# Four seven-product units in every second up block, and VectorE's low parts one operation a slot

### Which function is being tuned?

```python
D_MODEL = 2048; SEQ = 256; D_FF = 5504

def swiglu(h, w_gate, w_up, w_down):
    return (jax.nn.silu(h @ w_gate) * (h @ w_up)) @ w_down

def reference(x, ...):
    h = rmsnorm(x, ffn1_norm[l])
    x = x + 0.5 * swiglu(h, ffn1_w_gate[l], ffn1_w_up[l], ffn1_w_down[l])
    ...                                   # mixer and cross attention
    h = rmsnorm(x, ffn2_norm[l])
    x = x + 0.5 * swiglu(h, ffn2_w_gate[l], ffn2_w_up[l], ffn2_w_down[l])
    return x
```

### What does the change do?

Every up block with an odd number takes a fourth unit (contraction tiles 6 and 7); its first plain slot has two tiles in place of four, on both sides, and the order on the gate side becomes unit, plain, unit, plain, unit, unit, plain. Those are blocks 1, 3 and 5 of the first half and 1 and 3 of the second, in both feed-forwards: ten blocks.

VectorE splits a loaded slot (raw or plain) with one operation that waits for both halves of `w_hi`, in place of two that wait for one half each; made slots keep two. In a raw slot the three tiles that are multiplied now stand side by side. Taking sums from the accumulators (`take_first`, `take_second`) becomes one operation for both token tiles in place of two. A fourth set of token sums (`hS`) is kept, buffers move, and a unit of a down block is loaded with two transfers in place of one.

```diff
-RAW_PARTS = ((0, 1), (2, 4))
+RAW_PARTS = ((1, 2), (2, 4))
...
-                    DUOS.append(Duo(f, True, h, b, min(4, tiles - 4 * b) * P, [0, 2, 4], [(6, 4), (10, 3), (13, 3)]))
+                    DUOS.append(Duo(f, True, h, b, min(4, tiles - 4 * b) * P, *(("upupup", [0, 2, 4], [(6, 4), (10, 3), (13, 3)]),
+                                                                                 ("upupuup", [0, 2, 4, 6], [(8, 2), (10, 3), (13, 3)]))[b % 2]))
...
-        H_SUMS, A_SUMS = 3, (4, 3)
+        H_SUMS, A_SUMS = 4, (4, 3)
...
-            def lo_parts(c, parts, width, unit=None):
-
-                for i, (k0, k1) in enumerate(parts):
-                    if unit is not None and i == 1:
-                        dve.wait_ge(ev("combined"), 2 * unit + 2)
+            def lo_whole(c, k0, k1, width):
+
+                dve.wait_ge(hi_done, 2 * c + 2)
+                v.tensor_tensor(piece(w_lo, c % RAW, k0, k1, width), piece(raw, c % RAW, k0, k1, width),
+                                piece(w_hi, c % SPLIT, k0, k1, width).bitcast(F32), ALU.subtract).then_inc(lo_done, 2)
+
+            def lo_raw(c, n, width):
+
+                dve.wait_ge(ev("combined"), 2 * n + 2)
+                lo_whole(c, 1, 4, width)
+
+            def lo_made(c, width):
+
+                for i, (k0, k1) in enumerate(MADE_PARTS):
                     dve.wait_ge(hi_done, 2 * c + i + 1)
                     v.tensor_tensor(piece(w_lo, c % RAW, k0, k1, width), piece(raw, c % RAW, k0, k1, width),
                                     piece(w_hi, c % SPLIT, k0, k1, width).bitcast(F32), ALU.subtract).then_inc(lo_done, 1)
...
-                for t in range(TT):
-                    if d.up:
-                        w = d.width
-                        dve.wait_ge(ev("parts_taken"), m + 1)
-                        v.tensor_tensor(gate[:, t, 0:w], acc[:, GB[d.f], t, 0:w], gate[:, t, 0:w], ALU.add).then_inc(ev("first_taken"), 1)
...
+                if d.up:
+                    w = d.width
+                    dve.wait_ge(ev("parts_taken"), m + 1)
+                    v.tensor_tensor(gate[:, :, 0:w], acc[:, GB[d.f], :, 0:w], gate[:, :, 0:w], ALU.add).then_inc(ev("first_taken"), TT)
```

More of the change, by code:

```diff
@@ L76, in piece @@
     return ap if width == w else ap.rearrange("p (k n) -> p k n", n=w)[:, :, 0:width]
-PLAIN_PARTS = {n: halves(n) for n in range(2, 5)}
-RAW_PARTS = ((0, 1), (2, 4))
+RAW_PARTS = ((1, 2), (2, 4))
 MADE_PARTS = ((0, 2), (2, 4))
@@ L91 @@
     width: int
+    order: str
     units: list
@@ L96, with steps, parts_at @@
     seconds: list = field(default_factory=list)
+    def steps(self):
+        return [(kind, self.order[:i].count(kind)) for i, kind in enumerate(self.order)]
+    def parts_at(self):
+        left = self.order[self.order.rindex("u"):].count("p")
+        return ("p", len(self.plains) - left + 1) if left > 1 else ("second", 0)
     def place(self, c):
-        for n in range(max(len(self.units), len(self.plains))):
-            if n < len(self.units):
+        for kind, n in self.steps():
+            if kind == "u":
                 self.raws.append(c)
                 c += 2
-            if n < len(self.plains):
+            else:
                 self.firsts.append(c)
@@ L176, in layer @@
         w_lo = nc.alloc_sbuf_tensor_at("w_lo", [P, RAW, 4 * NW], F32R, offset=ring)
-        level_mask = sb("level_mask", [P, LEVELS, P], U8)
-        causal = sb("causal", [P, SEQ])
+        late = -(-nc.sbuf_base // 64) * 64
+        sb("late_fence", [P, (2 * KB + late - nc.sbuf_base) // 4])
+        level_mask = nc.alloc_sbuf_tensor_at("level_mask", [P, LEVELS, P], U8, offset=late)
+        causal = nc.alloc_sbuf_tensor_at("causal", [P, SEQ], F32, offset=late + KB)
         slab_bytes = 106 * KB + 512
@@ L251, in layer @@
         xoT_lo = at("xoT_lo", A0 + 44, [P, XH, SEQ], F32R)
[L252 to L257, removed]
+        hS_hi = at("hS_hi", A0 + 48, [P, 4, 4, P], F32R)
+        hS_lo = at("hS_lo", A0 + 56, [P, 4, 4, P], F32R)
+        hS_sum = at("hS_sum", A0 + 56, [P, 4, 4, P])
+        aS_hi = at("aS_hi", A0 + 64, [P, 4, 3, P], F32R)
+        aS_los = [at(f"aS_lo{n}", A0 + 70 + 1.5 * n, [P, 3, P], F32R) for n in range(3)]
+        aS_los.append(nc.alloc_sbuf_tensor_at("aS_lo3", [P, 3, P], F32R, offset=late))
+        aS_sums = [at(f"aS_sum{n}", A0 + 70 + 1.5 * n, [P, 3, P]) for n in range(3)]
+        aS_sums.append(nc.alloc_sbuf_tensor_at("aS_sum3", [P, 3, P], F32, offset=late))
         actT_sum = at("actT_sum", A0 + 24, [P, FA, SEQ])
-        flat = [at("flat_0", A0 + 20, [P, 2, SEQ]), at("flat_1", A0 + 22, [P, 2, SEQ]), at("flat_2", A0 + 72, [P, 2, SEQ])]
+        flat = [at(f"flat_{n}", A0 + 16 + 2 * n, [P, 2, SEQ]) for n in range(4)]
         memk_nat = at("memk_nat", A0 + 48, [P, MT, XH * P])
@@ L334, in number_ffn @@
                 for b in range(1 - h, -(-tiles // 4)):
[L335 removed]
+                    DUOS.append(Duo(f, True, h, b, min(4, tiles - 4 * b) * P, *(("upupup", [0, 2, 4], [(6, 4), (10, 3), (13, 3)]),
+                                                                                 ("upupuup", [0, 2, 4, 6], [(8, 2), (10, 3), (13, 3)]))[b % 2]))
                 for j in range(DB // 2):
[L337 to L338 removed]
+                    DUOS.append(Duo(f, False, h, j, NW, *(("upupupup", [0, 2, 4, 6], [(8, 4), (12, 4), (16, 4), (20, 4)]),
+                                                          ("upupupp", [0, 2, 4], [(6, 4), (10, 3), (13, 3), (16, 3)]))[h]))
             LAST[f] = len(DUOS) - 1
@@ L396, in layer @@
             for r in duo.raws:
-                fetches[r], fetches[r + 1] = 2 if duo.up else 1, 0
+                fetches[r], fetches[r + 1] = 2, 0
         M = slots["mix"]
@@ L405, in layer, with freed @@
         PARTS = [small[:, 0, :], small[:, 1, :], tr[:, 1, :]]
-        H_SUMS, A_SUMS = 3, (4, 3)
+        H_SUMS, A_SUMS = 4, (4, 3)
+        short = [c for d in DUOS for slots_ in (d.firsts, d.seconds) for c, (_, tiles) in zip(slots_, d.plains) if tiles == 2]
+        def freed(c, i):
+            return 2 * (c - SPLIT) + (2 if c - SPLIT in short else i + 1)
         def unit_number(m, n):
@@ L482, in load_unit @@
                         sp.wait_ge(slot_used, 2 * (c - RAW + 1))
+                        tiles = raw[:, c % RAW, :].rearrange("p (k n) -> p k n", k=4)
                         if d.up:
[L484 to L487, removed]
-                        else:
-                            dst = raw[:, c % RAW, :].rearrange("p (k n) -> p k n", k=2)
-                            sp.dma_start(dst, rows_of(wd, f0 + k, 2, slice(2 * d.block * NW, 2 * (d.block + 1) * NW))).then_inc(loaded[c % RAW], 16)
+                            n0 = n1 = (f0 + 4 * d.block) * P
+                            k0, wl, wr = k, wg, wu
+                        else:
+                            n0, n1 = 2 * d.block * NW, (2 * d.block + 1) * NW
+                            k0, wl, wr = f0 + k, wd, wd
+                        sp.dma_start(tiles[:, 1:3, 0:d.width], rows_of(wl, k0, 2, slice(n0, n0 + d.width))).then_inc(loaded[c % RAW], 16)
+                        sp.dma_start(tiles[:, 0:4:3, 0:d.width], rows_of(wr, k0, 2, slice(n1, n1 + d.width))).then_inc(loaded[c % RAW], 16)
                     def load_plain(c, side, k, tiles):
@@ L498, in load_plain @@
                             load(c, 0, rows_of(wd, f0 + k, tiles, slice(j * NW, (j + 1) * NW)), tiles, NW)
-                    for n, (k, tiles) in enumerate(d.plains):
-                        if n < len(d.units):
+                    for kind, n in d.steps():
+                        if kind == "u":
                             load_unit(d.raws[n], d.units[n])
-                        load_plain(d.firsts[n], 0, k, tiles)
+                            continue
+                        load_plain(d.firsts[n], 0, *d.plains[n])
                         if f == 1 and d.half == 1 and not d.up and d.block == 0 and n == 2:
@@ L707, in hi @@
                     if c >= SPLIT:
-                        act.wait_ge(slot_used, 2 * (c - SPLIT) + i + 1)
+                        act.wait_ge(slot_used, freed(c, i))
                     nc.scalar.activation(piece(w_hi, c % SPLIT, k0, k1, width), piece(raw, c % RAW, k0, k1, width), ACT.Copy).then_inc(hi_done, 1)
@@ L779, in flat_x @@
                                              scale=gains[:, col["ffn2_norm"] + k:col["ffn2_norm"] + k + 1])
-                    if n % 2:
-                        turned_hi(hT_hi, 4 * (n // 2), groups["x_o"] + n // 2, 0, gain=col["ffn2_norm"])
+                    if n == 1:
+                        turned_hi(hT_hi, 0, groups["x_o"], 0, gain=col["ffn2_norm"])
                         hi(slots["w_o"] + 3, 0, 4, NW)
@@ L811, in turn_round_hi @@
                 if v < A_SUMS[d.half]:
-                    act.wait_ge(ev("sums_made"), sums_number(m, max(0, v - 2)))
-                    nc.scalar.activation(flat[v % 3][:].rearrange("p k t -> p (k t)"), tr[:, 0, :], ACT.Copy)
```

(90 more changed lines are left out.)

### What does the profiler show before the change?

One profiled execution on the slowest core, in us unless ns is written; L12 is line 12 of the kernel. 1 busy time (PEld: TensorE's weight loads), 2 busy tenths in 40 slices (PEclk: granted clock), 3 DMA queues, 4 the chain that ended last, 5 costly groups with the idle time before them and its releaser, 6 DMA issues.

```text
span 1886.0 us, 23078 instructions
## 1 busy us (share of the span) xinstructions
PE 1877.8 (100%) x8836; PEld 1576.7 (84%) x8836; DVE 1550.6 (82%) x1955; ACT 1078.0 (57%) x1437; POOL 96.5 (5%) x98
## 2 busy tenths in 40 slices
PE   9999999999999999999999999999999999999999
PEld 8888888888889888988888888888888888888987
DVE  6999998979999867655666774689999978899986
ACT  7665555555656547545476655656565554555553
POOL 0000000000000001312260000000000000000000
PEclk9999999999999999999999999999999999999999
DMA  9656565656556665555443554456656665655655
GB/s 337 223 196 200 187 221 181 228 194 201 180 184 219 212 226 156 168 179 179 136 155 112 202 190 144 156 179 200 201 181 205 217 221 174 208 194 184 198 191 171
DMA packets 177294, 362.55 MB, mean 192 GB/s; under 512 B 8096, under 2 KB 19360, under 8 KB 176544
## 3 DMA queue, kind: packets, MB, share of 16 engines
q1 hardware_dynamic: 176896, 360.89, 57.1%
q10 hardware_dynamic: 288, 0.19, 0.0%
HBM read 358.95 MB, written 2.10 MB: 191 GB/s over the span
## 4 chain that ended last, share of the span: by engine, by line
PE 96%; DVE 1%; ACT 1%; POOL 1%; DMA 1%; issue 0%; SPq 0%; DVEq 0%; ACTq 0%; POOLq 0%
PE acc L1904 19%; PE acc L1903 19%; PE acc L1902 19%; PE acc L1891 8%; PE acc L1893 8%; PE acc L1892 8%; PE small L1902 2%; PE small L1904 2%; PE small L1903 2%; PE small L2102 2%; PE tr L1853 1%; PE tr L1904 1%; PE tr L1902 1%; PE tr L1903 1%; PE tr L1918 1%; DMA w_raw<-in_ffn_w_gate 1%
## 5 line engine op out<-in xcount | busy, mean ns | idle before, releaser
L1269 DVE TENSOR_TENSOR w_lo<-w_raw,w_hi 128x1024 fp32r<-128x1024 f32 (+2 forms) x720 | 724.6, 1060 | 66.6 <-ACT w_hi L709 47.0
L709 ACT ACTIVATE w_hi<-w_raw 128x1024 fp32r<-128x1024 f32 (+4 forms) x552 | 513.9, 963 | 168.9 <-PE acc L1904 124.4
L1902 PE MATMUL acc<-w_hi,hT_hi 128*128 128x512 f32 (+1 forms) x920 | 354.8, 386 | 0.0
L1904 PE MATMUL acc<-w_lo,hT_hi 128*128 128x512 f32 (+1 forms) x920 | 353.2, 384 | 0.0
L1903 PE MATMUL acc<-w_hi,hT_lo 128*128 128x512 f32 (+1 forms) x920 | 353.0, 384 | 0.0
L1198 DVE TENSOR_TENSOR w_lo<-w_raw,w_hi 128x1024 fp32r<-128x1024 f32 (+1 forms) x184 | 218.1, 1225 | 58.9 <-ACT w_hi L709 57.4
L803 ACT ACTIVATE w_hi<-w_raw 128x1024 fp32r<-128x1024 f32 (+1 forms) x176 | 182.3, 1044 | 112.1 <-DVE w_raw L1257 60.2
L1902 PE MATMUL acc<-w_hi,actT_hi 128*128 128x512 f32 x548 | 213.9, 390 | 0.0
L1904 PE MATMUL acc<-w_lo,actT_hi 128*128 128x512 f32 x548 | 213.3, 389 | 0.0
L1903 PE MATMUL acc<-w_hi,actT_lo 128*128 128x512 f32 x548 | 213.2, 389 | 0.0
L1904 PEld LDWEIGHTS acc<-w_lo,hT_hi 128*128 128x128 f32 x920 | 172.7, 188 | 32.5
(11 more groups left out here) (306 smaller groups left out, 2549.2 us busy)
## 6 DMA issues: line engine op xcount, KB each, us to landing
w_raw<-in_ffn_w_down SPq DMA_DIRECT2D x68, 1024.0 KB, 5.2
w_raw<-in_w_in SPq DMA_DIRECT2D x36, 1024.0 KB, 5.1
w_raw<-in_ffn_w_gate SPq DMA_DIRECT2D x38, 768.0 KB, 4.3
w_raw<-in_ffn_w_up SPq DMA_DIRECT2D x38, 768.0 KB, 4.4
w_raw<-in_ffn_w_gate SPq DMA_DIRECT2D x56, 512.0 KB, 3.9
w_raw<-in_ffn_w_up SPq DMA_DIRECT2D x54, 512.0 KB, 4.8
w_raw<-in_ffn_w_up SPq DMA_DIRECT2D x26, 1024.0 KB, 5.8
w_raw<-in_ffn_w_gate SPq DMA_DIRECT2D x24, 1024.0 KB, 5.0
```

What stands on the lines that cost most here:

```text
L709: nc.scalar.activation(piece(w_hi, c % SPLIT, k0, k1, width), piece(raw, c % RAW, k0, k1, width), ACT.Copy).then_inc(hi_done, 1)
L1269: v.tensor_tensor(piece(w_lo, c % RAW, k0, k1, width), piece(raw, c % RAW, k0, k1, width), piece(w_hi, c % SPLIT, k0, k1, width).bitcast(F ...
L1902: mm(dst, lhs_hi, wh, start=first, stop=False)
L1904: return mm(dst, lhs_hi, wl, start=False, stop=last)
```

### How fast was the old version?

| | before |
|---|---|
| time, median of 3 runs | 1888.04 us (1887.77 to 1888.15) |
| the profiled execution, its time | 1887.78 us |
| its span | 1886.0 us |
| PE busy | 1877.8 us (100%) |
| VectorE (DVE) busy | 1550.6 us (82%) |
| ScalarE (ACT) busy | 1078.0 us (57%) |
| granted TensorE clock | 1.00 |
| TensorE's share of the chain that ended last | 96% |
| low parts of the feed-forwards' slots on VectorE, L1269 | 720 operations, 724.6 us |

### What was predicted before the run?

The prediction took TensorE to bound the kernel, with VectorE hardly behind in the up blocks. VectorE's added work and waits, less merging savings and some absorption, were put at about 3 us in ten blocks, 30 us: 1918 us, range 1894 to 1936.

### Did it help?

The kernel now needs 3.6% more time.

| | before | after |
|---|---|---|
| time, median | 1888.1 us (1887.77 to 1888.45) | 1955.32 us (1953.91 to 1956.19) |
| the profiled execution: time, span | 1887.78, 1886.0 us | 1953.91, 1952.1 us |
| PE busy, matmul records | 1877.8 us, 8836 | 1899.8 us, 8806 |
| VectorE busy | 1550.6 us | 1582.9 us |

The ratio is 1.0356 (95% interval 1.0343 to 1.0368): the change costs 67 us. 0.002 of the span is 4 us, so the clock is not where the time went.

A forecast was written before the change was run, and what follows sets the result against it.

The forecast's parts named there:

- The win on TensorE: One product of three matmuls removed in each of ten blocks, 0.68 us each: at most 6.8 us won if TensorE stays the limit.
- The fourth unit's net work on VectorE: Odd up blocks: added subtractions and low parts, less two pieces saved by the short plain slots, cost VectorE 4.4 us.
- The wait through ScalarE: After taking the first sums, VectorE idles until ScalarE finishes activations and a high part: 2.5 to 3 us a block, from 1.76.
- The saving of the merged operations: Merging some eleven VectorE operations a block saves at most 0.15 us each, half where they overlap: 0.8 to 1.7 us.
- the sum over two blocks: VectorE's work of 82 to 83.5 us plus waits makes two up blocks 87 to 89 us, up from 84.8.
- some of it absorbed: VectorE's lead after the down blocks takes up part of the 2.5 to 4.5 us lost per odd block.
- Two units in a row: Where TensorE was expected to wait: VectorE needs over 6 us for each neighbouring unit, TensorE 4.8.

### Why was the prediction right in its direction and too small?

The forecast was slower, 1918 us, with 1936 us as the upper end; measured were 1955.3 us. In short: the ten odd up blocks went from TensorE's pace to that of a serial sequence on VectorE. The two neighbouring blocks read here took 42.4 us each before. With the four units, and VectorE's operations in the pieces of before, an odd block took 46.87 us and an even one 42.40 us, with VectorE's busy time 4.40 us higher in the odd one and its idling unchanged; with the merged operations on top the odd block took 48.59 us and the even one 43.21 us. Ten odd blocks made 61 of the 67 us.

- **The win on TensorE, at most 6.8 us.** One product of 0.68 us in each of ten blocks is gone, but it can show only where TensorE is the limit, and in the odd blocks it no longer was.
- **The fourth unit's net work on VectorE, 4.4 us a block: right.** Measured with the four units but without the merged operations: 4.40 us more busy time in an odd block, and a kernel 38.2 us slower.
- **The wait through ScalarE, 2.5 to 3 us: right in size.** VectorE idled 2.94 us there, 1.76 us before. What the forecast had not was a second new wait, 0.70 us ahead of the sums over the parts.
- **The saving of the merged operations, 0.8 to 1.7 us a block: too large, and the sign of the net effect was missed.** Merging took 0.4 to 0.6 us of busy time from a block, and with three units everywhere and the merges alone the kernel was 14.6 us slower. One piece of 1024 columns takes 1.22 us, but two step on in 2.27 us and one of 2048 in 2.20 us: neighbouring operations on VectorE overlap, so little was to be saved. What was lost is that ScalarE and TensorE used to go on after the first piece: behind the taking of the first sums ScalarE started after 1.25 us, and after 0.72 us before. The Trainium skill, "VectorE: DVE Perf Modes", section "Rules for kernel authors", advises to minimize the count of operations in a chain. VectorE's own time did fall with it, but the kernel does not bear it out where another engine waits for the first piece: the measurement decides, 14.6 us slower with fewer operations.
- **The step that failed is the sum over two blocks.** It put VectorE's work and waits in an odd and an even block at 87 to 89 us and, with 84.8 us before, the loss at 2.5 to 4.5 us for each odd block (the difference is 2.2 to 4.2), "some of it absorbed", so about 3 us. Measured were 91.80 us (48.59 and 43.21), 7.0 us more than before. VectorE was busy for 84.0 us of it, where the forecast had 82 to 83.5, and idle for 7.8 us, where it had 5 to 6: 2.94 us in each block, the 0.70 us and short gaps. And nothing was absorbed: the even block, too, took longer than TensorE's own 42.46 us, so VectorE had no lead to hand on, and the down blocks and all else gave back 1.3 us in the whole kernel.
- **Totals also hide where it is lost.** What counts is each stretch between two meetings of the engines. Between the first and the second unit TensorE has 7.96 us of work, and TensorE's starts lie 10.88 us apart, since the two-tile plain slot took 2.73 us from TensorE and only 1.2 us from VectorE. Behind the last unit TensorE has 19.72 us, 4.77 of them for that unit; the sums over the parts come after it, and from them to the next block's first low part VectorE needs 15.6 us, where TensorE has 14.95 us of work left. The starts lie 21.43 us apart. Leaving out VectorE's work for the fourth unit won 16.4 us, leaving out that for the second unit too another 24.3, and putting the merged operations back into pieces on top another 17.6, down to 1897.0 us. Loads and the work of ScalarE and TensorE were the same in all three.
- **The place was half right.** "Two units in a row" was where TensorE was expected to wait. It lost 1.94 us there out of 6.83 us in the odd block read; 2.92 us were lost ahead of the second unit and 1.71 behind the fourth. With the pair one place earlier the time was the same, 1955.9 us.

What stays open: the kernel with all three edits is still 8.9 us slower than the one before. An odd block there took 42.99 us from unit to unit against 41.77 us of TensorE's own work; the trace shows TensorE waiting in the first unit for the made slot's low part, which was not tested. Nor did any run change the number of slots, so what more of them would give is not known.

### What carries over to other kernels?

Where engines hand each other work through a few slots, don't compare their totals: cut the period at the points where one waits for the other, and compare both engines' work in each stretch. A trick that takes work from the busiest engine also takes away the time under which the next engine's work was hidden, and it can take more of that than it saves. Merging operations is worth what is left of their fixed part when neighbours overlap, here 0.07 us for a pair, and costs the head start that the first piece gave to whoever waits for it.

### What did the runs show of the hardware that was not expected?

TensorE's busy time rose from 1877.8 to 1899.8 us although the records of matmuls fell from 8836 to 8806, and in the odd block shown 43.76 us were busy where its own work is 41.77 us. A matmul behind a short wait is recorded with 0.50 us in place of 0.39, so part of the waiting is inside the records. The Trainium skill, "Perfetto Trace Analysis", section "Tensor Engine Instruction (MATMUL, LD_WEIGHTS)", says that the end time of a TensorE instruction is computed and not observed; this trace agrees, as matmul records of 0.39 us start 0.23 us apart. Distances between starts are the safer measure.
